# Scaling the attention probabilities through a diagonal matrix in the transposing product, and another order of the expert units

**Trace summary.** One profiled execution on the slowest core, in us unless ns is written; L12 is line 12 of the kernel. 1 busy time (PEld: TensorE's weight loads), 2 busy tenths in 40 slices (PEclk: granted clock), 3 DMA queues, 4 the chain that ended last, 5 costly groups with the idle time before them and its releaser, 6 DMA issues.

```text
span 1846.4 us, 19987 instructions
## 1 busy us (share of the span) xinstructions
PE 1689.1 (91%) x8316; PEld 1033.2 (56%) x8316; DVE 473.0 (26%) x1015; ACT 278.6 (15%) x572; POOL 131.7 (7%) x265
## 2 busy tenths in 40 slices
PE   6999999967898599957899996899999999999997
PEld 3644684423344144413344442387777888888886
DVE  4545512101112012201111220245566312111101
ACT  3114421101011011101011110023214300200000
POOL 5781000000000000000000000010003000000000
PEclk7999999978999799978999998999999999999998
DMA  9566386999999999999999999963443344525340
GB/s 377 190 233 217 134 365 276 404 419 426 426 426 426 428 426 422 426 427 427 421 427 427 426 426 427 418 225 129 139 160 114 114 142 177 205 92 181 127 170 24
DMA packets 93918, 546.97 MB, mean 296 GB/s; under 512 B 6539, under 2 KB 18455, under 8 KB 62844
## 3 DMA queue, kind: packets, MB, share of 16 engines
q1 hardware_dynamic: 88960, 529.82, 70.8%
q0 software_dynamic: 4128, 14.42, 2.2%
q10 hardware_dynamic: 732, 1.38, 0.2%
HBM read 540.33 MB, written 7.62 MB: 297 GB/s over the span
## 4 chain that ended last, share of the span: by engine, by line
PE 64%; DMA 20%; SPq 1%; issue 0%; DVE 0%; ACT 0%; DVEq 0%
PE PS L1388 16%; DMA ring<-in_w 10%; DMA arena<-in_w 9%; PE PS L2338 8%; PE PS L1413 8%; PE PS L2177 5%; PE PS L2364 4%; PE PS L2190 3%; PE PS L2198 3%; PE PS L1364 2%; PE PS L2184 2%; PE PS L1424 2%; PE PS L2328 2%; PE PS L2206 1%; PE PS L1398 1%; PE PS L2224 1%
## 5 line engine op out<-in xcount | busy, mean ns | idle before, releaser
L1388 PE MATMUL PS<-arena 128*64 128x512 f32 (+2 forms) x984 | 273.0, 652 | 58.2 <-DMA ring<-in_w 40.2
L1388 PE MATMUL PS<-ring,arena 128*64 128x512 f32 (+2 forms) x928 | 224.6, 648 | 41.5 <-DMA arena<-in_w 28.2
L1388 PEld LDWEIGHTS PS<-arena 128*64 128x64 f32 (+2 forms) x984 | 84.2, 139 | 198.8 <-issue 198.2
L1388 PEld LDWEIGHTS PS<-ring,arena 128*64 128x64 f32 (+2 forms) x928 | 68.0, 136 | 154.5 <-issue 154.0
L2338 PE MATMUL PS<-arena,ring 128*128 128x256 f32 x704 | 152.6, 379 | 0.0
L1413 PE MATMUL PS<-ring,arena 128*64 128x512 f32 (+2 forms) x576 | 139.7, 615 | 12.4 <-DMA ring<-in_w 7.8
L1660 DVE TENSOR_SCALAR arena<-PS 128x512 f32<-128x512 f32 x28 | 19.4, 692 | 502.7 <-PE PS L1398 502.7
L2338 PEld LDWEIGHTS PS<-arena,ring 128*128 128x128 f32 x704 | 133.5, 190 | 18.0
L1413 PE MATMUL PS<-arena 128*32 128x512 f32 (+2 forms) x392 | 97.0, 630 | 9.7 <-DMA arena<-in_w 5.1
L1413 PEld LDWEIGHTS PS<-ring,arena 128*64 128x64 f32 (+2 forms) x576 | 45.9, 135 | 86.2 <-issue 86.2
L2177 PE MATMUL PS<-arena,ring 128*128 128x256 f32 x384 | 84.8, 380 | 0.0
(11 more groups left out here) (470 smaller groups left out, 2068.6 us busy)
## 6 DMA issues: line engine op xcount, KB each, us to landing
ring<-in_w SPq DMA_DIRECT2D x92, 2048.0 KB, 21.8
arena<-in_w SPq DMA_DIRECT2D x74, 2048.0 KB, 23.1
ring<-in_w_ada SPq DMA_DIRECT2D x24, 1024.0 KB, 9.6
arena<-in_w SPq DMA_DIRECT2D x24, 1024.0 KB, 20.4
cst<-in_w SPq DMA_DIRECT2D x24, 1024.0 KB, 21.0
ring<-in_w_in SPq DMA_DIRECT2D x22, 1024.0 KB, 12.1
ring<-in_w_up SPq DMA_DIRECT2D x20, 1024.0 KB, 7.7
ring<-in_w_gate SPq DMA_DIRECT2D x16, 1024.0 KB, 6.4
```

Source lines behind the costliest of these rows:

```text
L1388: m = pe.matmul(bank(("up", i, b))[rows[n], :], xs[:, k, rows[n]], tiles[n][:, b * 512:(b + 1) * 512], start=k == 0, stop=False, skip_grou ...
```

**Old kernel.**

- time, median of 3 runs: 1848.73 us (1848.19 to 1848.8)
- the profiled execution: its own time, and the span of its records: 1848.19 us, 1846.4 us
- PE busy: 1689.1 us (91%)
- DVE busy: 473.0 us (26%)
- ACT busy: 278.6 us (15%)
- DMA: 546.97 MB, mean 296 GB/s
- mean granted clock of TensorE: 0.953 of full speed
- chain that ended last: PE 64%, DMA 20% of the span

**Task.**

```python
def diff_attend(q, k, v, lam):
    s = jnp.einsum('bqhcd,bkhcd->bchqk', q, k).astype(jnp.float32) * DIFF_SCALE
    p = jax.nn.softmax(s, axis=-1)
    p = p[:, 0] - lam * p[:, 1]
    return jnp.einsum('bhqk,bkhe->bqhe', p.astype(v.dtype), v)

def mla_attend(q_nope, q_rope, k_nope, k_rope, v):
    s = (jnp.einsum('bqhd,bkhd->bhqk', q_nope, k_nope)
         + jnp.einsum('bqhr,bkr->bhqk', q_rope, k_rope)).astype(jnp.float32) * MLA_SCALE
    p = jax.nn.softmax(s, axis=-1)
    return jnp.einsum('bhqk,bkhe->bqhe', p.astype(v.dtype), v)

# 32 experts, 4 of them for each token
    def expert_block(args):
        xb, e = args
        hid = xb @ w1[e] + b1[e]
        return clamped_swiglu(hid[:, :D_FF], hid[:, D_FF:]) @ w2[e] + b2[e]
```

**Change tried.** A diagonal matrix carries the division, and the units are taken in another order.

The division by the softmax sum is no longer made on the 128x512 probabilities. VectorE instead scales the 128x128 identity, row by row, by the reciprocal sums, into one of three `diag` tiles, and TensorE's four transposes of a unit become four products of the probabilities (stationary) with that matrix (moving). A `diag` tile is written again only when the unit three before has been transposed. `SOFTS` is the list of the units in the order of their softmax. The expert units are the same 14 in another order: lanes 2, 4, 1, 2, 4, 1, 2, 4, 1, 2, 3, 2, 2, 2 instead of 2, 2, 4, 1, 2, 4, 1, 2, 4, 1, 2, 2, 2, 3.

```diff
--- before.py
+++ after.py
@@ -285,8 +285,7 @@
         sqh = [sqb[h // 2][:, h % 2 * 256:h % 2 * 256 + 256] for h in range(4)]
         c2p, rowb = take(8, 32), [take(512) for _ in range(2)]
         phase_at = at[0]
-        subd = [take(128) for _ in range(4)]
-        take(384)
+        diag, subd = [take(128) for _ in range(3)], [take(128) for _ in range(4)]
         rbs = take(2, 256)
         ctxT = take(8, 256)
         hT = take(8, 512)
@@ -662,7 +661,7 @@
                     w.wait_ge(p_ready, T["p", u])
                     room(G[s])
                     for b in range(4):
-                        i = pe.transpose(psum(s, b * 128, (b + 1) * 128), p[:, b * 128:(b + 1) * 128], ident)
+                        i = pe.matmul(psum(s, b * 128, (b + 1) * 128), p[:, b * 128:(b + 1) * 128], diag[SOFTS.index(u) % 3], start=True, stop=True, skip_group_check=True)
                     i.then_inc(pe_done, 1)
                 elif kind == "value":
                     h, t = u = s[1:]
@@ -1084,9 +1083,10 @@
                         p0, p1 = pbuf[ids_of[0] % 8], pbuf[ids_of[1] % 8]
                         own.count(dve.scalar_tensor_tensor(out=p0, in0=p1, scalar=csc[n], in1=p0, op0=ALU.mult, op1=ALU.add))
                     own.count(dve.reciprocal(dens[ids_of[0]], dens[ids_of[0]]))
-                    p0 = pbuf[ids_of[0] % 8]
-                    own.wait()
-                    dve.tensor_scalar(p0, p0, dens[ids_of[0]], None, ALU.mult).then_inc(p_ready, 1)
+                    if n >= 3:
+                        w.wait_ge(pe_done, G[("turn",) + SOFTS[n - 3]].n)
+                    own.wait()
+                    dve.tensor_scalar(diag[n % 3], ident, dens[ids_of[0]], None, ALU.mult).then_inc(p_ready, 1)
                 elif kind == "value":
                     _, h, t = s
                     w.wait_ge(tabs_out[3], 32)
@@ -1173,8 +1173,8 @@
 
 
 
-        MAIN_UNITS = [(0, 2, 0, 64), (5, 2, 0, 64), (20, 4, 0, 32), (2, 1, 0, 128), (7, 2, 0, 64), (24, 4, 0, 32), (3, 1, 0, 128),
-                      (9, 2, 0, 64), (28, 4, 0, 32), (4, 1, 0, 128), (11, 2, 0, 64), (13, 2, 0, 64), (15, 2, 0, 64), (17, 3, 0, 32)]
+        MAIN_UNITS = [(0, 2, 0, 64), (20, 4, 0, 32), (2, 1, 0, 128), (5, 2, 0, 64), (24, 4, 0, 32), (3, 1, 0, 128), (7, 2, 0, 64),
+                      (28, 4, 0, 32), (4, 1, 0, 128), (9, 2, 0, 64), (17, 3, 0, 32), (11, 2, 0, 64), (13, 2, 0, 64), (15, 2, 0, 64)]
         MORE_UNITS = [(r, 1, 128 if 2 <= r < 5 else 64, 128) for r in range(17)] + [(r, 2, 192, 64) for r in (0, 5)]
         MORE_UNITS += [(17, 3, 32, 32)] + [(r, 4, 32, 32) for r in (20, 24, 28)]
         FIXED = 2
```

**Forecast.** The prediction took TensorE to bound the attention stage and the weight stream the expert stage. It summed 1848.7 + 7.4 (diagonal products) - 1.8 (tail) = 1854.3 us, and expected 1854 us, between 1849 and 1858.5 us.

**Outcome.** Run time went up by 1.3%.

The changed kernel takes 1872.45 us (median of 4 runs, 1870.63 to 1873.15) against 1848.46 us (4 runs, 1847.92 to 1848.8): 24.0 us more, ratio 1.0129, 95% interval 1.0111 to 1.0146. Bytes moved (546.97 MB) and TensorE's busy time (1689.7 us against 1689.1) are unchanged.

A forecast was written before the change was run, and what follows sets the result against it.

The forecast's parts named there:

- The step that failed: Expert stage, 340 to 1200 us: DMA share 1.01 whatever unit runs, so weights set the pace and order moves no bytes.
- the tail: After the last weights land: down product's 24 instructions, 5.28 us, become 16, about 3.5 us, so 1.8 us less.
- The early stall that the prediction spoke of: Early expert stream, loads waiting for unit 1's first steps: share 0.64 over 20 us, about 7.2 us lost, should stay.
- The prediction's strongest rival: Early expert stream: four-lane blocks free more homes, ending the 7.2 us stall; 1847.1 us in all; chance of faster 0.13.
- The diagonal product: Attention stage on TensorE: 0.46 us more per set, 16 times, 7.4 us, all delaying the start of the expert stream.
- VectorE's shorter scaling: Attention stage: VectorE busy 6.32 of 10 us, so scaling 128 columns instead of 512 buys nothing.

**Why the prediction was wrong.**

The forecast was 1848.7 + 7.4 - 1.8 = 1854.3 us; the kernel took 1872.45 us, 24.0 us more than before.

**The main cause of the 24 us is the early part of the new order of expert units, which the prediction had at no cost.** With the order alone the kernel took 1862.99 us, and with only its early part 1863.13 us, against 1848.72 us before: 14.3 and 14.4 us. In the traces of the three kernels that start with lanes 2, 4, 1, 2 the weight stream moves 368 to 370 GB/s between 310 and 500 us, against 406 before, which is about 16 us of a stream that otherwise runs at 427. The new place of the three-lane unit near the end adds nothing visible to this, and the diagonal products add about 7 us.

**The step that failed** is the one that said: the stream runs at a share of 1.01 from 340 to 1200 us whatever unit runs, the bytes are the same, so the order changes nothing but the tail. The share of 1.01 was no property of the stream. It was a result of the old order, in which TensorE, behind 340 us, never lagged so far that the homes (the 2 MB places in memory into which the weights are loaded) all stayed occupied. The trace before held what was needed to see it: TensorE takes about as long for a unit of one lane as for one of two or four, while the bytes go with the lanes. Part of the up product of a one-lane unit took 6.87 us for 16 instructions and 20.60 us for 48 in the changed kernel. The same part of a two-lane unit, in the chain of the kernel before:

```profile
1047.05 7.02 PE PS L1388 x32
1054.07 1.17 PE PS L1433 x8
1055.23 20.75 PE PS L1388 x96
```

Half the instructions hardly shorten it, by some 2% at most: the lanes of a unit run beside each other on column strips of the array. The Trainium skill, "TensorEngine Tiling (Array Packing)", section "Key Properties", states that tiles operate independently and that different tiles can load weights and multiply in parallel; the trace agrees.

**How the stall comes about.** One load of 2.10 MB into a home takes 4.9 us at 427 GB/s. In the changed kernel TensorE has the last weights of the four-lane unit at 386.61 us and then works until 472.34 us, 85.7 us, on the down product of unit 0, the one-lane unit and the down product of the four-lane unit. For this work the stream has to bring 2 + 4 + 8 = 14 loads (half of the down weights of unit 0 had been loaded ahead), 69 us; in those 85.7 us it moved 354 GB/s, 14.5 loads. It is ahead, finds its homes still occupied, and waits: from 440 to 470 us it moved 271 GB/s, and the queue that issues the loads waited 29.6 of the 30 us for TensorE's products that use the homes. The kernel before, with the four-lane unit one place later, has 4 + 4 + 8 = 16 loads in the same stretch (nothing loaded ahead), 78 us. There TensorE had the last weights of the four-lane unit at 427.18 us and waited for the last of the 16 loads until 505.82 us, 78.6 us later, with 74.0 us of work in between and the stream at 426 GB/s. So the engine's time lay just under the stream's there and well over it here. With a two-lane unit there instead, four loads more fall into the same stretch, 18 of them are 88 us, and the stream ran at 417 GB/s from 390 to 470 us. With the one-lane unit third behind two two-lane units, and the four-lane unit only after it, the kernel took 1864.08 us, 15.6 us more than the 1848.52 us measured beside it; so an early one-lane unit is enough for a loss of this size. The account by loads is worked out from the list of loads and fits these runs; it was not tried with more homes, which would be the direct test.

**A second, smaller part of the early loss comes with the four-lane unit in second place.** With a four-lane unit second and a two-lane unit third, which takes the stall behind it away, the kernel still took 1857.24 us, 8.7 us more than 1848.52 us. 5.3 us of stream are lost there between 310 and 500 us. Another 4.8 us are lost between 600 and 650 us (386 GB/s against 427 before), again while TensorE is busy without a gap and the stream runs at 215 GB/s, so that part is a later stall of the first kind. The place of the early 5.3 us fits what the schedule does: only six homes are in the rotation until the down product of unit 0, a four-lane unit wants four at a time, and TensorE starves after each set (idle times of 11.73, 11.90 and 14.89 us in the changed kernel) and comes back at a lower clock (granted 0.50 from 380 to 390 us), 8.5 to 8.7 us for a set that takes 7.1 us at full clock, before it frees the homes. That the six homes are the reason was argued from the trace and not tried.

**The early stall that the prediction spoke of did stay**, as forecast: windows of 0.64 before and 0.70 after from 310 to 330 us. The prediction's strongest rival had it vanish; the new stalls were further on.

**The diagonal product was right in mechanism and about right in size.** A set of four transposes lets the next work start after 0.44 us, a set of four diagonal products after 0.90 us, measured in both traces, and 16 sets make the 7.4 us forecast. The arena load came 7.8 us later in the changed kernel; that this is so near to 7.4 is in part luck, as the clock was at half for about 7 us there and about 3 us in the kernel before. Counted from the first transposing set to the arena load and with the time lost at half clock taken out (an estimate from the windows), the stretch is 58.7 to 58.8 us in six traces with transposes and 65.7 and 65.9 us in two with diagonal products: 7.1 us. With the diagonal product alone the kernel took 1854.56 us, ratio 1.0032 (1.0017 to 1.0047), so 3 to 9 us more; nothing later gave it back. VectorE's shorter scaling brought about 0.3 us at the most by this estimate, the difference of 7.4 and 7.1. The Trainium skill, "TensorE: Matmul & The Clock Gate", section "Terms", gives a transpose mode that is 4x faster for FP32. The traces here show transposes of f32 data as the cheaper form, but by a factor of about 2.0 (0.90 over 0.44 us for a set, starts compared), and the measurement decides.

**The tail was forecast the wrong way.** The prediction counted the instructions left after the last weights land (24 to 16, 1.8 us less) as if the stream still ended the stage. With the three-lane unit moved ahead of the last two-lane units and nothing else, the kernel took 1851.72 us, ratio 1.0013 (0.9999 to 1.0026): 3.0 us more, not distinguished from none, but not 1.8 us less. In that trace the last down product (13.97 us) ran without any wait for weights. After TensorE's last wait, at 1176.42 us, the stream had the four loads of the last down product to bring, 4 x 4.9 = 19.6 us, while the chain to the end of the stage, nearly all of it TensorE's, took 32.0 us; so TensorE ended the stage and not the stream. In the full order the move adds nothing visible: the stage (from the first arena load of the experts to the end of their last unit) took 992.6 us with it and 992.5 us without it.

**What stays open.** The two halves measured alone sum to 20.1 us and the whole is 24.0 us. The intervals of the halves add up to cover the whole's lower end, and the halves were run on another occasion, beside a kernel before whose runs spread over 10 us. The profiled executions do not show the gap: there the halves are 5.3 and 16.2 us longer than the kernel before, 21.5 us together, and the whole 20.5 us. Whether a later start of the stream makes the stall dearer was not settled: the stage of the changed kernel (991.6 us) is no longer than that of the order alone (992.6 us), which speaks against it.

**What to carry to other kernels.**

A saturated stream in a profile says only that the present order keeps it fed; before work is reordered, count for each stretch both sides, the bytes that the stream must bring and the time that the engine needs, and look for a stretch in which the engine's time is longer than the homes can cover. A unit that costs the engine its full time but brings few bytes needs one with many bytes beside it; the position directly behind such a unit did no harm in the old order and still lost 10.7 us of stream where both came one place earlier. That it should wait until the full rotation of buffers is in use was argued here and not tried. Where TensorE leads, replacing transposes with real f32 products to save VectorE work is paid at TensorE's price.

**What the runs showed of the hardware that was not expected.**

The same wait of 0.81 us of TensorE (for ScalarE, between 205 and 212 us), with TensorE busy before it and 16 products of a single moving column (about 2 us) behind it, was followed by no fall of the granted clock in the trace of the diagonal product alone. In the other traces the clock fell to half (1.2 GHz) during these products or just behind them: for about 3 us in the kernel before, about 7 us in the changed one and about 10 us with the order alone, whose attention code is the same as before. By the windows these falls cost 1.7, 3.4 and 5.1 us, so they move the end of attention by some microseconds from one execution to the next. The kernel before:

```profile
207.00:211.00 4.00, 3.19 (x26) 3.00 (x26) 1.27 (x6) 2.63 (x5) 0.00 (x0) 0.93 0.02 4
211.00:214.00 3.00, 3.00 (x6) 0.89 (x4) 0.87 (x4) 1.88 (x2) 0.00 (x0) 0.53 0.00 0
214.00:218.00 4.00, 4.00 (x19) 2.09 (x18) 1.50 (x5) 1.38 (x3) 0.00 (x0) 1.00 0.00 0
```

The Trainium skill, "TensorE: Matmul & The Clock Gate", section "What's actually happening", states that the number of matmuls that run at the slow clock at a kernel's start varies from run to run of the same kernel. No run here shows that start, but in the middle of attention the slow stretch varied in the same way, between 3 and 10 us in six traces with the same attention code.
